# PEER down rows: full-array diagonal products replaced by four 64x64 products per slot

**Profile.** How to read it: one execution, slowest core, us unless ns; L and a number is a source line. 1 busy time by engine, 2 the same in 40 slices (tenths; PEclk the granted TensorE clock), 3 DMA queues, 4 the chain that set the end, 5 groups by cost and what they waited for, 6 DMA issues and landing times. The chain is left out here.

```text
span 3619.8 us, 38361 instructions
## 1 busy us (share of the span) xinstructions
PE 3011.2 (83%) x11628; PEld 1432.4 (40%) x11628; DVE 2584.7 (71%) x6361; ACT 1342.3 (37%) x4033; POOL 1442.2 (40%) x1241
## 2 busy tenths in 40 slices
PE   7997978898777778999898788988988977777777
PEld 5774853343323223434344333333434322323322
DVE  2675647886666667798977577999777666666664
ACT  3354213333333333236743332345633333333332
POOL 1200014554444435454445354544444444434443
PEclk9997989999999999999999999999999999999999
DMA  4101039999999999999999999999999999999998
GB/s 134 40 15 71 4 108 419 420 417 404 422 421 421 404 421 407 419 406 387 340 414 396 397 415 419 419 413 354 413 421 421 407 416 421 421 422 403 421 421 352
DMA packets 213533, 1289.21 MB, mean 356 GB/s; under 512 B 23632, under 2 KB 41040, under 8 KB 65744
## 3 DMA queue, kind: packets, MB, share of 16 engines
q0 software_dynamic: 165888, 1208.03, 81.3%
q1 hardware_dynamic: 47440, 78.74, 6.3%
HBM read 1282.29 MB, written 3.87 MB: 355 GB/s over the span
## 5 line engine op out<-in xcount | busy, mean ns | idle before, releaser
L1602 PE MATMUL banks<-ring,route 128*128 128x512 f32 (+1 forms) x4184 | 2023.5, 620 | 515.6 <-ACT route L1587 514.1
L1510 POOL DMA_INDIRECT ring<-in_uv,route x1152 | 1332.9, 1157 | 1665.6 <-PE banks L1602 1527.6
L1521 DVE SCALAR_TENSOR_TENSOR ring<-ring,XN 128x1024 f32<-128x1024 f32 x1152 | 1425.9, 1238 | 736.4 <-DMA ring<-in_uv,route 733.3
L1602 PEld LDWEIGHTS banks<-ring,route 128*128 128x128 f32 (+1 forms) x4184 | 742.5, 188 | 1627.7 <-issue 826.1
L1572 ACT ACTIVATE route<-route 128x2 f32<-128x2 f32 x576 | 117.3, 204 | 1825.6 <-DVE ring L1521 1825.2
L1587 ACT ACTIVATE route<-IDN,route 128x128 f32<-128x128 f32 x918 | 316.9, 386 | 3.8 <-PE banks L1602 2.8
L1577 ACT ACTIVATE route<-route 128x1 f32<-128x1 f32 x1152 | 276.6, 287 | 23.2
L1930 PE MATMUL banks<-own,QP 128*128 128x512 f32 (+1 forms) x400 | 177.0, 566 | 4.2 <-ACT QP L2021 2.2
L1572 ACT ACT_TABLE_LOAD x106 | 136.0, 1283 | 1.9
L1531 DVE SCALAR_TENSOR_TENSOR X<-ring,route,X 128x1024 f32<-128x1024 f32 x106 | 135.6, 1280 | 0.0
L1930 PEld LDWEIGHTS banks<-own,QP 128*128 128x128 f32 x400 | 76.7, 193 | 93.4 <-issue 82.5
(11 more groups left out here) (454 smaller groups left out, 3086.2 us busy)
## 6 DMA issues: line engine op xcount, KB each, us to landing
ring<-in_uv,route POOLq DMA_INDIRECT x1152, 12.9
own<-in_l_w_in SPq DMA_DIRECT2D x16, 1024.0 KB, 16.6
own<-in_l_w_out SPq DMA_DIRECT2D x8, 1024.0 KB, 16.6
own<-in_l_peer_wq SPq DMA_DIRECT2D x8, 1024.0 KB, 16.1
X<-in_x_prompt SPq DMA_DIRECT2D x8, 512.0 KB, 8.1
ring<-in_l_w_in SPq DMA_DIRECT2D x4, 1024.0 KB, 9.8
XN<-in_l_w_out SPq DMA_DIRECT2D x4, 1024.0 KB, 16.6
own<-in_l_peer_wq SPq DMA_DIRECT2D x7, 512.0 KB, 13.1
```

What stands on the lines that cost most here:

```text
L1510: pool.indirect_dma_start(self.ring[:, s % RING, :], None, self.io[f"uv{of_slot(s)[0]}"], bass.IndirectOffsetOnAxis(ap=self.EI[:, g % 2, k ...
L1521: dve.scalar_tensor_tensor(u, u, 1.0, self.XN[:, of_slot(s)[1], :], ALU.mult, ALU.mult, accum_out=self.HD[:, g % 2, k:k + 1]).then_inc(sel ...
L1602: m = pe.matmul(self.bank[1 + half][0:n, :], self.DG[:, (V_TENSOR[s] - 1) % 4, 0:n], self.ring[:, s % RING, D + 512 * half:D + 512 * half ...
```

**Old kernel.**

- median of 3 runs: 3621.74 us (3618.28 to 3622.82)
- profiled execution, span: 3619.8 us
- TensorE busy (matmul): 3011.2 us, 83%
- VectorE busy: 2584.7 us, 71%
- ScalarE busy: 1342.3 us, 37%
- GpSimd busy: 1442.2 us, 40%
- gathers: 1,152, 1208.03 MB of 1289.21 MB moved
- products of the down rows: 4,184 passes, 2023.5 us busy

**Computes.**

```python
eidx = jnp.take_along_axis(cidx, top_pos, axis=-1)
gate = jax.nn.softmax(top_s, axis=-1)
ue = u_tab[eidx]
ve = v_tab[eidx]
h = jax.nn.gelu(jnp.einsum('td,thkd->thk', xb, ue), approximate=False)
return jnp.einsum('thk,thkd->td', (gate * h).astype(ve.dtype), ve)
```

**Patch.** For the prompt tiles a slot's product of a 128x128 diagonal becomes products of 64x64 diagonals: rows 0 to 63 and 64 to 127 of the slot apart, and each for two halves of the columns, four in all. The first half of the columns is summed in bank 1 in the rows of its tokens. The second half is summed in bank 2 with the two halves of the rows exchanged, so that the four products lie in four different quarters of the array. ScalarE builds the diagonals as 128x64 (`FOLD` is two 64x64 identities, one above the other). At the end of a tile, ScalarE copies bank 2 out in two pieces that put the rows back (`act_turned`); at the end of the last tile VectorE reads that copy in place of the bank. The sample tiles keep their product; their second half of columns is now summed in rows 64 to 127.

```diff
-        self.DG = take([4, P])
+        self.DG = take([4, DEC])
...
     def act_take(self, act, j):
 
-        n = DEC if PASSES[j][1] == 4 else P
+        sample = PASSES[j][1] == 4
         act.wait_ge(self.v_tensor.h, V_TENSOR[ENDS[j] - 1])
         if j:
             act.wait_ge(self.summed.h, 2 * j)
-        for half in range(2):
-            act.activation(self.OUT[0:n, half, :], self.bank[1 + half][0:n, :], ACT.Copy).then_inc(self.taken.h, 1)
+        n = DEC if sample else P
+        act.activation(self.OUT[0:n, 0, :], self.bank[1][0:n, :], ACT.Copy).then_inc(self.taken.h, 1)
+        self.act_turned(act, sample)
+
+    def act_turned(self, act, sample):
+
+        ins = act.activation(self.OUT[0:DEC, 1, :], self.bank[2][DEC:P, :], ACT.Copy)
+        if not sample:
+            ins = act.activation(self.OUT[DEC:P, 1, :], self.bank[2][0:DEC, :], ACT.Copy)
+        ins.then_inc(self.taken.h, 1)
...
         for half in range(2):
+            if half:
+                dve.wait_ge(self.taken.h, 2 * j + 1)
             q = slice(512 * half, 512 * half + 512)
-            dve.tensor_tensor(self.X[0:n, t, q], self.bank[1 + half][0:n, :], self.X[0:n, t, q],
-                              ALU.add).then_inc(self.summed.h, 1)
+            dve.tensor_tensor(self.X[0:n, t, q], self.OUT[0:n, 1, :] if half else self.bank[1][0:n, :],
+                              self.X[0:n, t, q], ALU.add).then_inc(self.summed.h, 1)
...
-        on, cols = (self.FOLD, DEC) if of_slot(s)[1] == 4 else (self.ident, P)
...
-            act.activation(self.DG[:, n % 4, 0:cols], on, ACT.Copy,
+            act.activation(self.DG[:, n % 4, :], self.FOLD, ACT.Copy,
                            scale=self.WG[:, par, k + i:k + i + 1]).then_inc(self.diagonals.h, 1)
...
-        n = DEC if PASSES[j][1] == 4 else P
+        rows = [slice(0, P)] if PASSES[j][1] == 4 else [slice(0, DEC), slice(DEC, P)]
...
         for half in range(2):
-            m = pe.matmul(self.bank[1 + half][0:n, :], self.DG[:, (V_TENSOR[s] - 1) % 4, 0:n],
-                          self.ring[:, s % RING, D + 512 * half:D + 512 * half + 512],
-                          start=(s == first), stop=(s == final))
+            for q, i in enumerate(rows):
+                out = slice(0, DEC) if q == half else slice(DEC, P)
+                m = pe.matmul(self.bank[1 + half][out, :], self.DG[i, (V_TENSOR[s] - 1) % 4, :],
+                              self.ring[i, s % RING, D + 512 * half:D + 512 * half + 512],
+                              start=(s == first), stop=(s == final))
         m.then_inc(self.v_tensor.h, 1)
...
+            act.wait_ge(ex.v_tensor.h, V_TENSOR[-1])
+            act.wait_ge(ex.summed.h, 2 * (len(PASSES) - 1))
+            ex.act_turned(act, False)
```

**After the run.** Run time stayed within half a per cent, up by 0.21%.

| | before | changed |
|---|---|---|
| median of 8 runs each | 3620.37 us (3617.8 to 3622.82) | 3628.16 us (3621.35 to 3637.69) |
| profiled execution, span | 3619.8 us | 3619.7 us |
| ratio | | 1.0021, 95% interval 1.0012 to 1.003 |

The changed kernel is 0.2% slower, and its runs spread more. The profiled execution took 3621.63 us, one of the fastest of the eight, so its trace shows less of the loss than the median; a second trace of the same kernel, of 3626.69 us, is used beside it.

A forecast was written before the change was run, and what follows sets the result against it. The prediction took the DMA engines' stream of 1,152 gathers to bound the kernel from about 560 us on. It added 1 us for the tail to 3621.7 us, about 3622, and predicted 3621 us, range 3607 to 3633.

The forecast's parts named there:

- the sum of +1 us: Whole kernel: 3621.7 us plus 1 us from the end behind the last gather, about 3622 us; same time given chance 0.6.
- the gathers set the pace: From about 560 us to the end, DMA engines bound a stream of 1,152 gathers; share 1.01 from 2530 to 3560 us.
- four products cost 1.72 us, nothing is won: Slot products on TensorE: second passes run beside next first ones, 4 x 0.43 = 1.72 us a slot, as before.
- the DMA queue hides the rest: Outside the tail, changes in slot, diagonal (0.1 us a pair) and tile-end copy (about 0.5 us) times add nothing.
- the forecast's best case: Slot products: all four run at once, TensorE-full stretches win up to 10 us, giving 3612 us; chance of faster 0.22.
- the tail: Behind the last gather, with the sums of 1.29 us: it grows by about 1 us.

**Why the prediction was right and wrong.**

It said 3621 us, no change, and gave 3607 to 3633 us as the range. The measured median was 3628.16 us, 0.21% slower (interval 0.12% to 0.3%): within the range, but a slowdown that the sum of +1 us did not have. The range held because the gathers set the pace. That the sum came as near as 7 us is partly luck: the reason it gave for winning nothing was false, and a loss was missing from it.

**Right: the gathers set the pace.** From 2530 to 3560 us the DMA engines were fully busy before and after (share 1.01), and the 175 us that TensorE gained there brought nothing.

**Wrong: "four products cost 1.72 us, nothing is won".** The step took the overlap from 64x64 products that the kernel already had, and these lie in two quarters of the array only; that pace fits two products at a time just as well as a chain of second passes beside first ones. With four different quarters a pair of slots takes 1.95 us at the full clock, where the forecast's steps add up to 4.1 us: about 0.86 us a slot, half. When the second half of the columns was summed without exchanging the rows, so that two quarters were used, a pair took 3.65 us. The Trainium skill, in TensorEngine Tiling (Array Packing), Key Properties, says that different tiles can load weights and multiply in parallel; the 1.95 us agree.

**Missing: the clock.** This is the main cause of the measured outcome, and the step that failed: the forecast kept TensorE's clock as it was, without a reason, and so put nothing in its sum for it. With half the work per slot TensorE waits longer for the next diagonals (934 us in all, 516 us before), and its granted clock falls to 1.2 GHz for part of the time: mean 0.839 of full speed, 0.966 before. At 3010 us a pair of slots behind 3.10 us of idling took 3.40 us; the pair before it, behind 1.27 us, took 1.95 us, and the one before that, behind 0.89 us, 3.66 us. In the quiet stretches that costs nothing, as the gathers are slower anyway. Around 2420 to 2480 us, where attention products of the second layer stand between the slots, it does: the clock was 0.63 instead of 0.97, and a mixer product of two passes took 2.07 us instead of 1.12 us. VectorE, which works on such products between the dot products of the slots, waited 2.78 and 2.94 us for two of them, where before it waited not at all and 1.31 us. So two dot products came 5.72 and 8.57 us behind the ones before them instead of 2.42 and 5.73 us: that is all of the 6.1 us that 32 successive slots there (the dot products 672 to 704) lost in both traces of the changed kernel against the 85.0 us before. Ring buffers were then released late (GpSimd waited 3.0 us instead of 2.1 us for each), and the share of the DMA engines fell from 0.91 to 0.77.

The test was to keep TensorE busy there: four more products per slot, of zero weights, behind 74 slots around that stretch and nowhere else. The clock in it was 0.94, the two dot products came 2.42 and 6.32 us behind the ones before them, the 32 slots took 85.4 us, and the kernel took 3621.95 us against 3628.48 us without them. The two medians come from two chips, on which the kernel before agreed within 0.1 us; the ratios to it are 1.0001 (0.9992 to 1.001) and 1.0025 (1.0015 to 1.0036). The Trainium skill, in TensorE: Matmul & The Clock Gate, HAM oscillation, tells of a kernel in which TensorE, waiting for data at each step, falls back to the slow clock at every one of them. The trace agrees in part: the clock falls again and again, but not at every pair of slots (3.66, 1.95 and 3.40 us in a row), and the wait is for ScalarE's diagonals.

**Wrong in consequence: "the DMA queue hides the rest".** It does in the quiet stretches. In the mixers' stretches TensorE's time decides when VectorE gets to its next dot product and when ring buffers come free. That the forecast's best case (all four products at once, stretches full of TensorE work win up to 10 us) did not come is the same cause: it priced the passes at the full clock. From 1780 to 1810 us one trace of the changed kernel had the clock at 1.00, and the DMA share rose from 0.96 to 0.99; the other had it at 0.82, and the share was 0.95.

**Wrong size, without weight: the tail.** It was to grow by 1 us and grew by 0.3 us (5.08 to 5.40 us from the start of the last pair's products to the end of the last sum), with the products mostly at half clock.

**What stays open.** With the rows not exchanged, so that only two quarters were used, the mean clock was back (0.974), and the 32 slots around 2420 us took 85.3 us, yet the kernel took 3628.3 us. TensorE was 53 us busier than before the change, and another product behind a slot's started 519 ns after the start of the slot's last pass instead of 429 ns. Changes of shape are the likely reason: one small 64x64 product behind each slot of the kernel before cost 27 us, but that run had more than twice as many changes, and the small products too. Those two runs and the one with zero products behind every slot lose much in one place. The dot products 448 to 576, which stretch from 1724 to 2097 us and took 373.0 us before, took 377.5 us with the rows not exchanged, 384.2 us with the small products and 380.0 us with the zero products, against 370.4 and 375.4 us in the two traces of the changed kernel. TensorE has least room there (busy 59.30 of 60 us from 1780 us on before the change), which fits the price of changes of shape, though no run tried it there alone. In the changed kernel the same changes cost little, since the zero products in one stretch brought it back to the time before; that its shorter slot products leave TensorE more room is the likely reason, not shown. With zero products behind every slot the kernel still took 3623.33 us, 3 us above before (ratio 1.0007, interval 0.9999 to 1.0016, so not clear of zero).

**What to carry to other kernels.**

An engine that is off the critical path in most stretches can lose by being made faster: when TensorE idles more, its clock may fall, as here from 0.966 to 0.839 of full speed, and then everything else on it runs slower, where it matters too. Before pricing a saving on TensorE, ask what its clock will do and which other products share it, stretch by stretch. And take the overlap of small products only from products that lie in the same quarters of the array as the planned ones.

**What the runs showed of the hardware.**

- Four 64x64 products of 512 float32 columns in the four quarters of the array, two of them writing different rows of one PSUM bank, run at once: 16 passes (two slots) in 1.95 us at 2.4 GHz, against 3.65 us with two quarters.
- A product of another shape starts later: 519 ns after the start of a last 64x64 pass of 512 columns, instead of 429 ns behind a full-array pass without a change of shape (medians at mostly full clock). The Trainium skill, in TensorEngine Tiling (Array Packing), Key Properties, says that a change of tiling mode drains TensorE; the 90 ns fit that.
- Work that computes nothing can pay: zero products behind 74 slots took 6.5 us off the changed kernel (3628.48 to 3621.95 us).
